# A new order for the first stage of a decoder layer, and zero products that run into an open sum

### What is the reference?

```python
mod = (silu(c) @ w_ada + b_ada)[:, None, :]
sh1, sc1, gt1, sh2, sc2, gt2 = split(mod, 6)
h = rmsnorm(x, g_pre_mix) * (1 + sc1) + sh1
v_pool, x_conv, gate_b, gate_c = split(h @ w_in)
y_pool = pool_mixer(concat(pool_buf, v_pool), pos0, pool_w, pool_scale)
conv_in = concat(conv_buf, gate_c * x_conv)
y_conv = gate_b * causal_dwconv(conv_in, conv_w)
x = x + gt1 * rmsnorm(concat(y_pool, y_conv) @ w_out, g_post_mix)
h2 = rmsnorm(x, g_pre_ffn) * (1 + sc2) + sh2
a, b = split(causal_dwconv(concat(ffn_buf, h2 @ ffn_w_up), ffn_conv_w))
x = x + gt2 * rmsnorm((silu(a) * b) @ ffn_w_down, g_post_ffn)
```

### Which lines change?

The string of steps is another one: the pair of tiles 10 and 11 is loaded second, tiles 12, 14 and 15 come before the last of the starting sums, tiles 8 and 9 after them. The bytes that the planner counts for the gate's spread rise from 0.8 to 2 MB. After the order is fixed, a second walk (`retime`) with a DMA rate of 295 instead of 315 GB/s gives the times from which the zero products are counted. Between the first and the last step of chunk 0's sum, every TensorE operation with a modelled gap of at least 0.35 us gets zero products that add into the open PSUM bank of that sum and wait only for the zeros. Elsewhere the limit for zero products goes from 110 to 52 us of the model's time, and `FILL` from 0.85 to 0.9.

```diff
 PROJ = """
-T:0 T:1 T:2 a:0 T:6 T:3 T:7 T:4 a:1 T:5 a:2 s:0,0 s:1,0 a:3 a:4 s:0,1 s:2,0 a:5 T:8 s:1,1 s:3,0 s:2,1 s:4,0
-s:3,1 T:9 a:6 a:7 s:5,0 s:6,0 s:7,0 s:4,1 O:1,0 s:5,1 O:0,0 s:6,1 s:7,1 T:10 m:0,1 T:11 O:2,0 O:2,1 T:16 M:2 K
-m:0,0 W:0,0 T:12 W:2,0 S O:3,0 W:1,0 m:0,4 O:1,1 P:3,1 O:0,1 W:3,0 v:0,0 P:2,2 P:0,2 W:2,1 m:1,0 I T:13 T:14
...
+T:0 T:10 a:0 T:1 T:2 T:3 T:11 T:6 T:12 a:1 T:4 T:7 a:2 a:3 s:0,0 s:1,0 T:5 T:14 s:0,1 s:2,0 a:4 s:3,0 s:4,0 a:5
+a:6 a:7 s:5,0 s:6,0 T:15 s:7,0 O:3,0 O:2,0 O:1,0 s:1,1 m:0,0 T:13 s:2,1 O:0,0 s:3,1 W:3,0 M:3 s:4,1 s:5,1 T:16
+s:6,1 W:2,0 W:0,0 s:7,1 T:8 O:2,1 S P:3,1 T:9 O:0,1 W:1,0 M:2 m:0,1 m:0,4 P:3,2 W:3,1 m:1,4 m:0,3 O:1,1 W:2,1
...
 """
-    PAD, FILL, PADDED = 0.2139, 0.85, 110.0
+    SLOW, LATE = 295e3, 0.05
+
+    def retime(self):
...
+    PAD, FILL, PADDED = 0.2139, 0.9, 52.0
 
     def keep_warm(self, zeros):
         t = 0.0
+        hot = None
         for o in self.ops["pe"]:
             gap, end = o.start - t, t
             t = o.start + o.cost
+            if o is self.hot[1]:
+                hot = None
+            if o is self.hot[0]:
+                hot = self.hot[2]
+            elif hot is not None and gap >= 0.35:
+                o.pad, o.early, o.pads = hot, [zeros], int(self.FILL * gap / self.PAD)
+                zeros.need = True
+                continue
             if o.pad is None or gap < 0.5 or o.start > self.PADDED:
                 continue
...
     def finalize(self, esems, zeros):
         self.order()
+        self.retime()
         self.keep_warm(zeros)
...
+    hot = []
+
     def start_mm(kc, c):
...
-        return padded(o, PSF[:, start_b[gs[0], c], :], 512, kc == 0)
+        padded(o, PSF[:, start_b[gs[0], c], :], 512, kc == 0)
+        if c == 0 and kc in (0, KC - 1):
+            hot.append(o)
...
     def gate_load(n):
...
-              s_gt, 4, reads=[r_gsc[n]], writes=[r_gt], nbytes=800000, row=2048)
+              s_gt, 4, reads=[r_gsc[n]], writes=[r_gt], nbytes=2000000, row=2048)
...
+    K.hot = hot + [lambda e: e.matmul(PSF[:, start_b[0, 0], :], ZERO[:, 0:128], ZERO, start=False, stop=False)]
     K.finalize(esems, zeros)
```

More of the change, by code:

```diff
@@ L48 @@
 PROJ = """
-T:0 T:1 T:2 a:0 T:6 T:3 T:7 T:4 a:1 T:5 a:2 s:0,0 s:1,0 a:3 a:4 s:0,1 s:2,0 a:5 T:8 s:1,1 s:3,0 s:2,1 s:4,0
-s:3,1 T:9 a:6 a:7 s:5,0 s:6,0 s:7,0 s:4,1 O:1,0 s:5,1 O:0,0 s:6,1 s:7,1 T:10 m:0,1 T:11 O:2,0 O:2,1 T:16 M:2 K
-m:0,0 W:0,0 T:12 W:2,0 S O:3,0 W:1,0 m:0,4 O:1,1 P:3,1 O:0,1 W:3,0 v:0,0 P:2,2 P:0,2 W:2,1 m:1,0 I T:13 T:14
[L52 to L55, removed]
+T:0 T:10 a:0 T:1 T:2 T:3 T:11 T:6 T:12 a:1 T:4 T:7 a:2 a:3 s:0,0 s:1,0 T:5 T:14 s:0,1 s:2,0 a:4 s:3,0 s:4,0 a:5
+a:6 a:7 s:5,0 s:6,0 T:15 s:7,0 O:3,0 O:2,0 O:1,0 s:1,1 m:0,0 T:13 s:2,1 O:0,0 s:3,1 W:3,0 M:3 s:4,1 s:5,1 T:16
+s:6,1 W:2,0 W:0,0 s:7,1 T:8 O:2,1 S P:3,1 T:9 O:0,1 W:1,0 M:2 m:0,1 m:0,4 P:3,2 W:3,1 m:1,4 m:0,3 O:1,1 W:2,1
+P:2,2 P:2,3 P:1,2 v:0,0 m:1,0 W:1,1 v:1,0 W:0,1 W:1,2 v:0,1 m:0,2 K C I v:0,2 W:2,2 v:0,3 W:3,2 P:1,3 N R m:1,1
+Y:1 Z v:1,1 P:3,3 P:0,2 W:2,3 P:0,3 L W:2,4 W:0,2 m:1,2 v:1,4 v:1,2 Y:0 m:1,3 W:0,3 W:0,4 v:1,3 W:3,3 W:1,3 A:6
+A:7 U:3,4 U:3,0 U:2,4 U:2,0 U:2,1 B A:0 w U:3,1 W:3,4 U:2,2 v:0,4 A:2 A:5 A:3 A:4 g U:3,2 U:2,3 F W:1,4 U:3,3 G
+A:1
 """
@@ L271, in order, with push, done @@
         self.makespan = t
-    PAD, FILL, PADDED = 0.2139, 0.85, 110.0
+    SLOW, LATE = 295e3, 0.05
+    def retime(self):
+        users = {o: [] for o in self.all}
+        wait = {o: len(o.deps) for o in self.all}
+        for o in self.all:
+            for d in o.deps:
+                users[d].append(o)
+        turn = {e: 0 for e in self.ENGS}
+        busy = {e: False for e in self.ENGS}
+        queue = {"sp": [], "pool": []}
+        events = []
+        seq = [0]
+        port = [0.0, 0.0]
+        t = 0.0
+        ready = {o for o in self.all if not wait[o]}
+        left = len(self.all)
+        def push(at, kind, o):
+            seq[0] += 1
+            heapq.heappush(events, (at, seq[0], kind, o))
+        def done(o):
+            o.end = t
+            for u in users[o]:
+                wait[u] -= 1
+                if not wait[u]:
+                    push(t + (0.0 if o.eng == u.eng == "pe" else self.HOP[o.eng] + self.LATE), "ready", u)
+        while left:
+            for e in self.ENGS:
+                if busy[e] or turn[e] >= len(self.ops[e]) or self.ops[e][turn[e]] not in ready:
+                    continue
+                o = self.ops[e][turn[e]]
+                turn[e] += 1
+                busy[e] = True
+                o.start = t
+                c = o.cost
+                if o.dma:
+                    push(t + c, "free", o)
+                    continue
+                if o.port:
+                    c += max(0.0, port[e != "pool"] - t)
+                    port[e == "pool"] = t + c
+                push(t + c - self.OVER[e], "free", o)
+                push(t + c, "done", o)
+            live = [q for q in queue.values() if q]
+            nxt = events[0][0] if events else 1e9
+            head = None
+            rows = sum(q[0][0].row for q in live)
+            for q in live:
+                f = t + q[0][1] * rows / (self.SLOW * q[0][0].row)
+                if f <= nxt:
+                    nxt, head = f, q
+            for q in live:
+                q[0][1] -= (nxt - t) * self.SLOW * q[0][0].row / rows
+            t = nxt
+            if head is not None:
+                push(t + self.DMA_OUT, "landed", head.pop(0)[0])
+                continue
+            _, _, kind, o = heapq.heappop(events)
+            if kind == "ready":
+                ready.add(o)
+            elif kind == "free":
+                busy[o.eng] = False
+                left -= 1
+                if o.dma:
+                    push(t + self.DMA_IN, "moving", o)
+            elif kind == "moving":
+                queue[o.eng].append([o, float(o.nbytes)])
+            else:
+                done(o)
```

### Where does the old version spend its time?

One profiled execution on the slowest core, in us unless ns is written; L12 is line 12 of the kernel. 1 busy time (PEld: TensorE's weight loads), 2 busy tenths in 40 slices (PEclk: granted clock), 3 DMA queues, 4 the chain that ended last, 5 costly groups with the idle time before them and its releaser, 6 DMA issues.

```text
span 715.2 us, 11905 instructions; the slowest of 8 cores (710.0 to 715.2 us)
## 1 busy us (share of the span) xinstructions
PE 691.9 (97%) x4022; PEld 329.2 (46%) x4022; DVE 454.2 (64%) x612; ACT 318.9 (45%) x600; POOL 230.3 (32%) x231
## 2 busy tenths in 40 slices
PE   6889999999899999999999999999999999999996
PEld 2435544444444444444444444454444444444443
DVE  2729599664688787777777333157777777769303
ACT  4258654334576864444444211154444445423111
POOL 1100012000777743344444222214324242323320
PEclk8999999999999999999999999999999999999998
DMA  8998879999998579358999968103244333062322
GB/s 233 213 230 140 204 133 172 163 176 177 216 236 307 188 132 164 60 110 143 156 158 162 221 194 266 60 31 74 51 95 78 60 59 60 1 238 98 127 88 75
DMA packets 31980, 102.81 MB, mean 144 GB/s; under 512 B 11632, under 2 KB 12144, under 8 KB 27056
## 3 DMA queue, kind: packets, MB, share of 16 engines
q0 software_dynamic: 9072, 47.71, 39.8%
q1 hardware_dynamic: 22848, 54.33, 25.1%
HBM read 127.02 MB, written 20.63 MB: 206 GB/s over the span
## 4 chain that ended last, share of the span: by engine, by line
PE 90%; issue 3%; DVE 2%; ACT 2%; POOL 1%; DMA 1%; DVEq 0%; SPq 0%; ACTq 0%; POOLq 0%
PE ps L541 84%; PE ps L856 2%; PE ps L551 1%; PE ps L534 1%; PE ps L559 1%; DMA big<-x 1%; DVE big L576 1%; POOL big L580 1%; ACT xnp L572 1%; DVE ah L757 1%; POOL e L580 0%; ACT big L572 0%; DVE stat L691 0%; ACT stat L572 0%; ACT L572 0%
## 5 line engine op out<-in xcount | busy, mean ns | idle before, releaser
L541 PE MATMUL ps<-ah,ring 128*128 128x512 bf16 (+2 forms) x2240 | 405.3, 342 | 1.6 <-DVE big L576 0.8
L541 PEld LDWEIGHTS ps<-ah,ring 128*128 128x128 bf16 x2240 | 188.2, 98 | 212.5 <-issue 4.3
L576 DVE SCALAR_TENSOR_TENSOR big<-ps,misc,big 128x1023 f32<-128x1023 f32 (+1 forms) x176 | 224.9, 1282 | 73.2 <-ACT halo L572 30.7
L580 POOL TENSOR_TENSOR g<-big 128x1024 bf16<-128x1024 f32 x44 | 104.5, 2375 | 173.6 <-DVE big L580 96.3
L572 ACT ACTIVATE big<-ps,misc 128x1024 f32<-128x1024 f32 x88 | 97.9, 1114 | 139.8 <-PE ps L541 139.8
L541 PE MATMUL ps<-wdn,g 128*128 128x512 bf16 (+2 forms) x726 | 153.1, 373 | 0.0
L541 PEld LDWEIGHTS ps<-wdn,g 128*128 128x128 bf16 x726 | 69.9, 98 | 81.1 <-issue 0.4
L580 POOL TENSOR_TENSOR big<-big 128x256 f32<-128x256 f32 (+2 forms) x35 | 52.9, 1522 | 110.7 <-DVE big L576 97.1
L572 ACT ACTIVATE big<-ps 128x1024 bf16<-128x1024 f32 (+4 forms) x31 | 29.0, 937 | 122.8 <-PE ps L541 106.6
L691 DVE RECIPROCAL stat<-stat 128x1 f32<-128x1 f32 (+1 forms) x64 | 9.9, 159 | 96.3 <-ACT stat L572 96.0
L541 PE MATMUL ps<-wo,by 128*128 128x512 bf16 x256 | 57.0, 379 | 1.4 <-DVE stat L691 1.4
(11 more groups left out here) (150 smaller groups left out, 461.1 us busy)
## 6 DMA issues: line engine op xcount, KB each, us to landing
ring<-w_up POOLq DMA_DIRECT2D x22, 1024.0 KB, 10.0
y<-big SPq DMA_DIRECT2D x23, 512.0 KB, 2.8
big<-y SPq DMA_DIRECT2D x16, 512.0 KB, 4.7
big<-x SPq DMA_DIRECT2D x7, 1024.0 KB, 8.0
wdn<-w_down POOLq DMA_DIRECT2D x11, 512.0 KB, 12.2
wg<-w_gate POOLq DMA_DIRECT2D x4, 1024.0 KB, 15.7
big<-x SPq DMA_DIRECT2D x8, 512.0 KB, 11.1
scp<-w_scp POOLq DMA_DIRECT2D x8, 384.0 KB, 7.1
```

What stands on the lines that cost most here:

```text
L541: inst = e.matmul(bank_ap, l, r, start=(first and i == 0), stop=(last and i == len(pairs) - 1))
L576: return K.op("dve", lambda e: e.scalar_tensor_tensor(out, in0, s, in1, op0, op1), reads=reads, writes=writes, cost=c_dve(n), port=not any ...
L580: return K.op(eng, lambda e: e.tensor_tensor(out, in0, in1, op), reads=reads, writes=writes, cost=c_dve(n) if eng == "dve" else c_pool(n), ...
```

### How long did it take before?

| | before |
|---|---|
| time, median of 3 runs (lowest to highest) | 716.88 us (716.53 to 720.89) |
| time of the profiled execution | 716.71 us |
| span of its slowest core (core 1), of all cores | 715.2 us, 710.0 to 715.2 us |
| mean granted TensorE clock of the cores | 0.990 to 0.998 |
| TensorE busy on core 1 | 691.9 us, 97% of the span |
| TensorE's share of the chain that ended last | 90% |
| zero products on core 1 | 74, 21.0 us |

### What did the forecast say?

In the first 55 us TensorE was taken to wait for DMA transfers of x and weights, then to work unbroken from about 49 us. Sum: 716.9 - 1.7 - 2.4 + 2.9 = 715.7 us, range 709 to 721 us.

### What happened to the run time?

The edit saved 0.63% of the run time.

| | before | after |
|---|---|---|
| time, median of 6 runs each | 718.57 us | 713.07 us |
| ratio after to before, 95% interval | | 0.9937 (0.9918 to 0.9957) |
| time of the profiled execution | 716.71 us | 712.6 us |
| span of its slowest core, of all cores | 715.2 us, 710.0 to 715.2 us | 711.1 us, 707.8 to 711.1 us |
| zero products on the slowest core | 74, 21.0 us | 100, 27.1 us |

A forecast was written before the change was run, and what follows sets the result against it.

The forecast's parts named there:

- The step that failed: Gate's spread: the larger count only moves transfers in the plan, behind work that fills TensorE; no term in the sum.
- The clock: Start of the sum, first 55 us: zero products throughout should keep the clock up and save 1.7 us.
- Transposes moved out of the unbroken stretch: Stretch from about 49 us: six tiles' transposes move ahead, two tiles' behind, net four of 0.61 us, saving 2.4 us.
- Two more megabytes of x ahead of the last starting weights: Loads at the start: 7.6 us at 276 GB/s, less the old wait for pair 4, leaves a cost of 2.9 us.
- Nothing from dropping zero products in later stages: Stages after 60 us: dropping zero products brings nothing, as none ran there.

### Why was the prediction right, and where its steps were wrong?

The forecast was a small gain, 715.7 us with 709 to 721 us as its range, and 713.07 us was measured, 0.63% under the kernel before. Range and direction were right; the forecast gain was 1.2 us, the measured one about 4.5 us (0.63% of 717). That the range held is in part luck: the largest part of the gain that the runs isolate was in no term of the sum.

**The main cause.** The new string of steps makes the gain: with it and the larger count for the gate, but the old rules for zero products, the ratio is 0.9940 (0.9923 to 0.9957), against 0.9937 with everything. The new rules for zero products alone give 0.9992 (0.9977 to 1.0006). Between a third and a half of what the string gives is the gate's product standing earlier before the output projection. Moved by one convolution unit in the old kernel it gives 0.9967 (0.9952 to 0.9982), which is 2.4 us; moved back by one unit in the changed one it takes the ratio from 0.9937 to 0.9961 (0.9943 to 0.9979), 1.7 us, and these two intervals overlap. In the old kernel the last of the transfers that spread the gate landed at 180.2 us on the slowest core, and the first eviction of the output projection began at 180.3 us, 10.5 us after its first product; where the transfers are early, that takes 7.4 to 7.6 us.

**The step that failed.** The prediction gave the gate no term: its larger count, it said, only moves transfers in the plan, behind work that fills TensorE. On the count alone it was right: with the old count the changed program has the same order of instructions on TensorE, DVE, ACT and GpSimd and the same zero products, and differs only in SyncE's order of stores and loads behind the spread; no run measured that by itself. What failed is "behind work that fills TensorE". In the kernel before, those transfers ended last for the first eviction on six of the eight cores. On the slowest core TensorE stood for 1.4 us until that eviction had ended, and within the next 30 us for 0.5 and 1.0 us more, where the two cores with an early gate waited 0.3 us. The new string, which the sum priced by its first 55 us only, also puts the gate's product earlier and so takes this wait away. Cores with the same work spanned 710.0 to 715.2 us before, and 707.8 to 711.1 us after.

**The clock, forecast to save 1.7 us by zero products through the start.** The size is near: seven of eight cores lost clock between 44 and 56 us before, and their output projection started at 168.9 us in the mean against 167.34 us on the one that didn't, core 2: 1.5 us. Six of the seven had lost clock between 10 and 20 us as well; the seventh, core 7, had not, and it came to the output projection at 168.49 us, 1.15 us behind core 2. At the first product of the convolution the two are 2.2 us apart; core 2 then lost 0.9 us to a wait of its own. Two things were wrong: in the new string the clock doesn't need the zero products in the open sum, and a warmer clock isn't time won by itself. With the new string and 33 ordinary zero products in place of those in the open sum the clock stays at 1.00 on all cores too. With the zeros of the new rules in the old string it stays at 1.00 and the time is unchanged: the first product of the convolution comes 1.05 us sooner on the mean core, the output projection doesn't, and one reason seen is that TensorE then waits 0.4 to 1.7 us on three cores for convolution weights.

**Transposes moved out of the unbroken stretch, forecast at net four times 0.61 us.** Before the first product of the convolution TensorE now does 112 transposing products instead of 88 on every core, three tiles more. In a dense stretch one tile moves the next instruction by 0.44 us (56.50 to 56.95), not by 0.61, its busy time with the overlap. The term was 1.3 us instead of 2.4.

**Two more megabytes of x ahead of the last starting weights, forecast to cost 2.9 us.** On two cores that both ran at full clock from 10 to 56 us (core 2 before, core 3 after) the first convolution product starts at 51.56 and at 53.61 us: 2.05 us later, near the forecast, though this also holds what the 100 zero products instead of 74 and the three tiles add there. The line of core 2 before:

```profile
51.56 5.34 PE L541 MATMUL ps<-ah,ring 128*128 128x512 bf16 x24
```

Yet the output projection starts at 167.34 and 165.62 us, so 3.8 us are won between. Of these 1.3 us are the transposes and 1.6 us are waits that core 2 had before (0.9 us for a normed tile, 0.7 us for the convolution's sample bias) and that are gone; 0.9 us isn't accounted for. The wait for the normed tile was core 2's alone: on the other seven cores the same stretch falls from 114.7 to 112.0 us, 2.7 us, of which 1.3 us are the transposes and 0.7 to 0.9 us the bias. On the mean core the first convolution product comes 1.85 us later (53.80 and 55.65 us) and the stretch up to the output projection is 2.87 us shorter, which leaves the 1.0 us gained there. The waits were in the trace and no term of the sum held them. The rest of the string's gain, about 2 us by the difference of runs and 1.0 us by these traces, was isolated by no run.

**Nothing from dropping zero products in later stages** was right: there were none after 60 us in either kernel.

### What carries over to other kernels?

When cores with equal work end 5 us apart, mark one event that all have and compare the cores before and behind it; a core whose first consumer starts as a transfer lands names the wait, whatever small operation the list of waits shows. Look then at what else counts on the semaphore that it waits for. A pause filled with zero products isn't won: price a warmer clock by what the engine meets when it comes sooner. A planner's string has parts that lean on each other, so judge a piece of it both ways, added to the old one and taken from the new one.

### What did the runs show of the hardware that was not expected?

A clock lost at 10 to 20 us, in a stretch that seemed to be waiting for transfers anyway, can reach the end in full. Two cores of the same execution of the changed kernel: core 2 (granted clock 0.80 from 8 to 14 us and 0.66 from 10 to 20) and core 3 (1.00 in both). The timeline of TensorE on core 2 (start, duration; L620 and L1626 are zero products):

```profile
13.29 6.82 PE L620 MATMUL ps<-zero 128*128 128x512 bf16 x19
...
29.50 7.50 PE L1626 MATMUL ps<-zero 128*128 128x512 bf16 x34
...
168.95 1.89 PE L627 MATMUL ps<-wo,by 128*128 128x512 bf16 x8
```

The same on core 3:

```profile
12.49 4.26 PE L620 MATMUL ps<-zero 128*128 128x512 bf16 x19
...
26.16 7.50 PE L1626 MATMUL ps<-zero 128*128 128x512 bf16 x34
...
53.61 5.34 PE L627 MATMUL ps<-ah,ring 128*128 128x512 bf16 x24
...
165.62 1.89 PE L627 MATMUL ps<-wo,by 128*128 128x512 bf16 x8
```

The 19 zero products took 6.82 us on core 2 and 4.26 us on core 3, and they stand in front of a transpose; 0.80 us of the distance was there when they began (13.29 against 12.49). At the zero products of the open sum the distance of the two cores is 3.34 us (29.50 against 26.16), at the first convolution product 3.34 us (56.95 against 53.61), at the first product of the output projection 3.33 us (168.95 against 165.62), and at the end 3.3 us (711.1 against 707.8). No later wait takes the delay up: between the 19 zero products and those of the open sum TensorE has five waits, as long on core 2 as on core 3 (1.05 us the longest), and from there to the output projection it waits once, for 0.2 us, on both, its gaps being filled by zero products of fixed number. Before the stretch TensorE had been idle for 3.83 us on core 2 and 2.30 us on core 3, after its first 24 zero products. The granted clock of 0.50 found in the kernel before (core 3, 48 to 52 us) is the lower of the engine's two levels, 1.2 GHz, 1.00 the upper, 2.4 GHz; the 0.66 of core 2 is a mean over a stretch with both.

The Trainium skill, page "TensorE: Matmul & The Clock Gate", section "Part 1: The HAM clock gate (the "warmup" mystery)", says that the throttled clock is the default and that activity releases it, so idle time puts it back. This case's trace agrees in part: on core 4 of the kernel before, the clock falls in and behind a stretch in which TensorE was busy for only 2.07 of 4 us (0.89 from 44 to 48 us, 0.68 from 48 to 52). But core 2, as little busy in the same stretch, kept 1.00 in both, and no run shows what made the difference:

```profile
44.00:48.00 4.00, 2.06 (x28) 1.28 (x26) 1.67 (x7) 3.33 (x6) 0.00 (x0) 1.00 1.00 159
48.00:52.00 4.00, 4.00 (x27) 2.02 (x25) 1.53 (x4) 3.40 (x8) 0.53 (x1) 1.00 0.96 260
```

The same page of the Trainium skill also says that dense work on three or more cores of a die brings the clock to 13/16. The profiled executions before and after don't show it: with all eight cores at work the granted clock stays at 1.00 from 160 to 240 us on every core. The rule isn't refuted by this, since the lowest mean clock named in the section on the result, 0.81, is close to 13/16; no profile here covers such an execution.
